# Decoder layer on 8 cores: the first norm's root applied to results and rope tables, and the projections of two plain heads in the first stage

## The diff under test

The bf16 copy of x now carries only the gain. The reciprocal root of a position is a column value (`rcol`, 128 positions on partitions) instead of a row on all partitions: the sums of squares are matmuls with one output column. V and z are multiplied by it when they leave PSUM, plain heads' K get it through the scale of the exponent (`rS`), plain heads' Q through a row `rrow`. For the MoBA heads the 12 rope tables are multiplied by it once, on GpSimd during the first attention phase, after a round trip of the root through HBM, and stored for later heads. Heads 8 and 9 (plain) come first. Their V and z are one projection of 264 columns, and K and Q of both (but for one K group and three Q slots) are made in the first stage. V is taken out of PSUM by VectorE instead of ScalarE. The mask matmul takes its weights from a broadcast column of the identity instead of `esel`.

```diff
-ORDER = [0, 1, 2, 3] + list(range(8, 16)) + [4, 5, 6, 7]
+ORDER = [8, 9, 0, 1, 2, 3] + list(range(10, 16)) + [4, 5, 6, 7]
...
+for _g in range(8):
+    PRO[4 * _g + 4] = [(0, 'K', _g)]
+    if _g < 6:
+        PRO[4 * _g + 6] = [(1, 'K', _g)]
+    if _g % 2 == 0:
+        PRO[4 * _g + 7] = [(0, 'Q', _g // 2)]
+PRO[33] = [(0, 'C', 0), (1, 'Q', 0)]
+PRO[34] = [(0, 'E', 0), (1, 'K', 6)]
+NPRO = 35
+SEQ1 = [('K', 7), ('Q', 1), ('Q', 2), ('Q', 3)]
...
     def sp_heads():
...
+                if p == 0:
+                    if k % 3 == 0 and k // 3 < 12:
+                        sp_table(k // 3)
+                    if k % 3 == 0 and 1 <= k // 3 < 13:
+                        sp_table_out(k // 3 - 1)
...
+    def pool_table(r):
...
+            t = cs[r % 2][:].rearrange("p (a b) -> p a b", a=2)
+            pool.tensor_tensor(out=t, in0=t, in1=rk[KTAB[r] % 2][:].unsqueeze(1).to_broadcast([128, 2, 512]), op=ALU.mult).then_inc(s_tsc, 1)
...
+    def pe_w(n):
...
+        for kc in range(KC):
+            ins = pe.matmul(ps[:, BANK[i], 0:264], lhsT=src[:, kc, c0:c0 + 128], rhs=wvz[:, kc, :], start=(kc == 0), stop=(kc == KC - 1))
+        ins.then_inc(s_unit, 1)
+
+    def pe_sums(n):
...
+            for k in range(8):
+                ins = pe.matmul(ps[:, (2, 7)[n % 2], n:n + 1], lhsT=sq[(2 * n + q) % 4][:, k, :], rhs=onesb[:, 0:1], start=(q + k == 0), stop=(q + k == 8))
...
-                ins = pe.matmul(ps[:, b + t, 0:SQ], lhsT=esel[:, blk * 128:blk * 128 + 128], rhs=maskT[p % 2][:, SQ * s:SQ * (s + 1)], start=False, stop=True)
+                ins = pe.matmul(ps[:, b + t, 0:SQ], lhsT=identb[:, blk:blk + 1].to_broadcast([128, 128]), rhs=maskT[p % 2][:, SQ * s:SQ * (s + 1)], start=False, stop=True)
...
-            act.activation(out=Pb[n % 3][:, 0, :], in_=ps[:, b, 0:SQ], func=AF.Exp, scale=SCALE, bias=fb[p % 2][:, k:k + 1])
+            act.activation(out=Pb[n % 3][:, 0, :], in_=ps[:, b, 0:SQ], func=AF.Exp, scale=rS[:, 2 * blk:2 * blk + 1], bias=fb[p % 2][:, k:k + 1])
...
-    def act_gain(n):
...
-        for kc in range(8):
-            ins = act.activation(out=xt[n % 4][:, kc, 0:w], in_=xt[n % 4][:, kc, 0:w], func=AF.Copy, scale=gain(G_ATTN, kc))
-        ins.then_inc(s_xgain, 1)
...
     def act_rstd(n):
...
+        act.activation(out=rcol[:, n:n + 1], in_=ps[:, (2, 7)[n % 2], n:n + 1], func=AF.Ln, scale=1.0 / D, bias=epsc[:]).then_inc(s_ln, 1)
         act.wait_ge(s_ln, n + 1)
+        act.activation(out=rcol[:, n:n + 1], in_=rcol[:, n:n + 1], func=AF.Exp, scale=-0.5).then_inc(s_rs, 1)
...
-        for kc in range(8, KC):
-            dve.scalar_tensor_tensor(out=xnT[:, kc, c0:c0 + w], in0=xt[n % 4][:, kc, 0:w], scalar=gain(G_ATTN, kc), in1=rs[n % 2][:, 0:w], op0=ALU.mult, op1=ALU.mult)
-
-        dve.wait_ge(s_xgain, n + 1)
-        dve.tensor_tensor(out=xnT[:, 0:8, c0:c0 + w], in0=xt[n % 4][:, 0:8, 0:w], in1=rs[n % 2][:, 0:w].unsqueeze(1).to_broadcast([128, 8, w]), op=ALU.mult).then_inc(s_xn, 1)
+        dve.tensor_tensor(out=src[:, 8 * q:8 * q + 8, c0:c0 + 128], in0=xp[SLOT[i]][:], in1=GAINSB(q).to_broadcast([128, 8, 128]), op=ALU.mult).then_inc(s_xn, 1)
+
+    def dve_vw(n):
...
+        dve.scalar_tensor_tensor(out=spz[:, :, n], in0=ps[:, b, 256:264], scalar=rcol[:, n:n + 1], in1=bfr[:], op0=ALU.mult, op1=ALU.add).then_inc(s_zb, 1)
+        dve.tensor_scalar(out=VV[:, :, 8192 + 128 * n:8192 + 128 * n + 128], in0=ps[:, b, 0:256].rearrange("p (a b) -> p a b", a=2),
+                          scalar1=rcol[:, n:n + 1], scalar2=None, op0=ALU.mult).then_inc(s_vw, 1)
```

More of the change, by code:

```diff
@@ L49 @@
 ROPE = [('K', 0), ('Q', 0), ('K', 1), ('K', 2), ('Q', 1), ('K', 3), ('K', 4), ('Q', 2), ('K', 5), ('K', 6), ('Q', 3), ('K', 7)]
-SEQ0 = "K0 V0 Q0 K1 V1 K2 V2 Q1 K3 V3 K4 V4 Q2 K5 V5 K6 V6 Q3 K7 V7 G0 T0 T1".split()
 SEQ = "K0 V0 Q0 K1 V1 K2 V2 Q1 K3 V3 K4 V4 Q2 K5 K6 V5 Q3 K7 V6 G0 V7 T0 T1".split()
-MEM_A = 5
-UNITS = []
-STEPS = {}
-for _p in range(NH):
-    seq = SEQ0 if _p == 0 else [u for u in SEQ if MOBA[_p] or u[0] not in 'GT']
+MEM_A = 6
+NT = 32
+PRO = {}
+for _g in range(8):
[8 more added lines that the diff above has]
+SEQ1 = [('K', 7), ('Q', 1), ('Q', 2), ('Q', 3)]
+UNITS = []
+for _n in range(NPRO):
+    if 1 <= _n <= NT:
+        UNITS.append((0, 'W', _n - 1))
+    UNITS += [u for u in PRO.get(_n, []) if u[1] in 'KQ']
+STEPS = {1: {}}
+_k = 1
+for _kind, _i in SEQ1:
+    UNITS.append((1, _kind, _i))
+    if _kind == 'K':
+        STEPS[1].setdefault(_k, []).append((_kind, _i, 0, None))
+        STEPS[1].setdefault(_k + 1, []).append((_kind, _i, 1, None))
+        _k += 4
+    else:
+        STEPS[1].setdefault(_k, []).append((_kind, _i, 2, None))
+        _k += 3
+for _p in range(2, NH):
+    seq = [u for u in SEQ if MOBA[_p] or u[0] not in 'GT']
     if _p == MEM_A:
@@ L91, with _slot @@
 LASTU = [max(i for i, u in enumerate(UNITS) if u[0] == p) + 1 for p in range(NH)]
[L93 to L105, removed]
+STAGE1 = UDONE(1, 'K', 6)
+PLAINK = [u for u in UNITS if u[1] == 'K' and not MOBA[u[0]]]
+PLAINQ = [u for u in UNITS if u[1] == 'Q' and not MOBA[u[0]]]
+KDONE = {u: i + 1 for i, u in enumerate(PLAINK)}
+QDONE = {u: i + 1 for i, u in enumerate(PLAINQ)}
+def _slot(i):
+    if i < 48:
+        return i % 8
+    return (8, 4, 8, 8)[(i - 48) // 4] + i % 4
+SLOT = [_slot(i) for i in range(2 * NT)]
+SLOTNO = [SLOT[:i].count(SLOT[i]) for i in range(2 * NT)]
+BEFORE = [max([k for k in range(i) if SLOT[k] == SLOT[i]], default=None) for i in range(2 * NT)]
+INIT = [('w', 0, 2), ('w', 1, 2), ('w', 0, 0), ('w', 1, 0), ('w', 0, 1), ('w', 1, 1)]
+STG = []
 for _p in range(NH - 2):
@@ L180, in build_program @@
     s_hin = [sem("hT_in%d" % i) for i in range(4)]
-    s_xt = [sem("xt_in%d" % i) for i in range(4)]
+    s_xs = [sem("x_in%d" % i) for i in range(12)]
+    s_first, s_stgc, s_rkout = sem("first_const_in"), sem("second_stage_in"), sem("rstd_out")
+    s_rr = [sem("rstd_row_in%d" % i) for i in range(4)]
+    s_rrk = [sem("rstd_keys_in%d" % i) for i in range(2)]
+    s_tin = [sem("table_in%d" % i) for i in range(2)]
+    s_tout = [sem("table_out%d" % i) for i in range(2)]
+    s_tsc = sem("table_scaled")
+    s_hsq, s_hsum, s_hln, s_hrs, s_xnh = (sem(n) for n in ("halo_sq", "halo_sum", "halo_ln", "halo_rstd", "halo_xn"))
+    s_vw, s_rS = sem("V_of_first_two"), sem("key_scale")
+    s_kk, s_qq = sem("plain_k"), sem("plain_q")
     s_cs = [sem("cs_in%d" % i) for i in range(2)]
@@ L185, in build_program @@
     s_mixout = [sem("mix_out%d" % i) for i in range(2)]
-    s_hback = [sem("h_back%d" % i) for i in range(16)]
+    hback = [(s_xs[c], 16 * SLOT.count(c)) for c in range(12)] + [(s_rr[i], 16) for i in range(4)]
     s_yout = sem("y_out")
@@ L268, in build_program @@
[L268 to L271, removed]
+    kT, qT, maskT = [kT0, kT1], [q0, q1], [m0, m1]
+    aG = [aX + 16448 * ((g + 1) // 2) + 16384 * (g // 2) for g in range(8)]
+    aSlot = [aG[6] + 4096 * i for i in range(4)] + [aG[7] + 4096 * i for i in range(4)] + [aCs, aCs + 4096, aStage, aStage + 4096]
@@ new lines, in build_program @@
+    xp = [over("xp%d" % i, [128, 8, 128], F32, aSlot[i]) for i in range(12)]
+    sq = [over("sq%d" % i, [128, 8, 128], BF16, (aK2, aK2 + 2048, aKbf, aEnd)[i]) for i in range(4)]
+    wvz = over("wvz", [128, KC, 264], BF16, aM)
+    wq0 = over("wq0", [128, KC, 128], BF16, aM + 8448)
+    trif = over("trif", [128, 128], F32, aM + 12544); order4 = over("order4", [128, 128], F32, aM + 13056)
+    assert aM + 13568 <= aDacc + 2064
+    wk0 = wvv
+    VSTEP = (aK1 + 8192 - aV0) // 2
+    VV = over("VV", [128, 2, VSTEP], BF16, aV0 - 16384)
@@ new lines, in build_program @@
+    assert aV0 - 16384 + 4 * VSTEP <= 229376
+    V = [VV[:, i, 8192:8192 + 4096].rearrange("p (t d) -> p t d", d=128) for i in range(2)]
+    stage2 = over("stage2", [128, 2048], F32, aCs)
+    xq = over("xq", [128, KC, 8], F32, aV0 + 256 * 25); wzf = over("wzf", [128, KC, 8], F32, aV0 + 256 * 27)
+    sqq = over("sqq", [128, KC, 8], BF16, aV0 + 256 * 29)
+    spz = Cc
+    Tb = over("Tb", [128, 2, 128], F32, aK2); Es = over("Es", [128, 8, 32], F32, aK2 + 1024)
+    rk = [over("rk0", [128, 512], F32, aKbf), over("rk1", [128, 512], F32, aK2 + 2048)]
@@ L351, in ws_cast, with sp_x @@
         e.wait_ge(s_wpool if WSENG[w] == 'pool' else s_wact, WSVAL[w])
[L354 to L358, removed]
-        else:
-            sp.dma_start(out=xt[n % 4][:, :, 0:128], in_=xr_d[7 * (n // 8) + n % 8 - 1].rearrange("p (k c) -> p k c", k=KC)).then_inc(s_xt[n % 4], 16)
+    def sp_x(i):
+        if SLOT[i] >= 8 and SLOTNO[i] == 0:
+            sp.wait_ge(s_wc, len(INIT))
+        if BEFORE[i] is not None:
+            sp.wait_ge(s_xn, BEFORE[i] + 1)
+            sp.wait_ge(s_sq, BEFORE[i] + 1)
+        sp.dma_start(out=xp[SLOT[i]][:].rearrange("p a b -> p (a b)"), in_=xr_d[i // 2, i % 2]).then_inc(s_xs[SLOT[i]], 16)
@@ new lines, in sp_init, with sp_rstd @@
+    def sp_init(j):
+        kind, a, b = INIT[j]
+        if j >= 2:
+            sp.wait_ge(s_wc, CASTNO[INIT[j - 2]])
```

(160 more changed lines are left out.)

342 lines of the change are left out of this document (165 added, 177 removed).

## What the kernel has to compute

```python
def rmsnorm(x, g):
    xf = x.astype(jnp.float32)
    y = xf * lax.rsqrt(jnp.mean(xf * xf, axis=-1, keepdims=True) + RMS_EPS)
    return (y * g.astype(jnp.float32)).astype(x.dtype)
...
        xn = rmsnorm(h, attn_norm_g[l])                # D_MODEL 2048, SEQ 4096
        proj = xn @ w_in[l]
        qa, ka, va, qf, kf, vf, zf = jnp.split(proj, splits, axis=-1)   # 8 + 8 heads of 128
        qa = rope(split_heads(qa, N_MOBA_HEADS), pos)
        ka = rope(split_heads(ka, N_MOBA_HEADS), pos)
        o_moba = moba_attention(qa, ka, va)            # own block, top 3 past blocks of 256
        log_f = jax.nn.log_sigmoid(zf.astype(jnp.float32) + b_f[l].astype(jnp.float32))
        o_fox = forgetting_attention(qf, kf, vf, log_f)  # "plain" heads: no rope, no mask
        mixed = jnp.concatenate([merge_heads(o_moba), merge_heads(o_fox)], axis=-1)
        h = h + mixed @ w_o[l]
        h = h + cross_attention(...)
        h = h + conv_ffn(...)
    return rmsnorm(h, final_norm_g)
```

## The kernel as it stood

| What | Value |
|---|---|
| Time, median of 3 | 2779.95 us (2775.96 to 3247.74) |
| Span of the profiled execution, slowest core | 2776.5 us (cores 2764.3 to 2776.5) |
| PE / DVE / ACT / POOL busy over the span | 95% / 51% / 46% / 20% |
| PE busy share from 40 to 200 us, by stretches of 40 us | 32.05, 31.78, 30.39, 30.04 us of 40 |
| Granted TensorE clock in these stretches | 0.91, 0.74, 0.87, 0.87; from 240 us on 1.00 |
| ACT busy in the same stretches | 36.49, 37.91, 38.76, 28.75 us of 40 |
| DMA from 40 to 160 us | 29.47 MB, mean 246 GB/s, the main queue's packets 81.9% of the engines' time |
| VectorE's running sum (one instruction for each attention step), 700 to 800 us | 42 steps in 100 us, PE busy all the time |

### Profiler output for the unedited kernel

How to read it: one execution, slowest core, us unless ns; L and a number is a source line. 1 busy time by engine, 2 the same in 40 slices (tenths; PEclk the granted TensorE clock), 3 DMA queues, 4 the chain that set the end, 5 groups by cost and what they waited for, 6 DMA issues and landing times.

```text
span 2776.5 us, 65715 instructions; the slowest of 8 cores (2764.3 to 2776.5 us)
## 1 busy us (share of the span) xinstructions
PE 2641.5 (95%) x24340; PEld 1975.4 (71%) x24340; DVE 1405.7 (51%) x2560; ACT 1274.9 (46%) x2391; POOL 557.1 (20%) x357
## 2 busy tenths in 40 slices
PE   4779999999999999999999999899999999999996
PEld 3567777777777777777777666588888888854442
DVE  5765665445344444356656721467677666720004
ACT  7973444455555555554434534544444444422211
POOL 1011221001001100012211057631111111124223
PEclk9889999999999999999999999999999999999998
DMA  8853322122112211033222475256444444454453
GB/s 247 248 148 104 103 88 84 50 80 95 50 51 80 81 45 39 29 107 107 91 92 76 131 271 175 73 167 210 152 152 151 145 147 152 136 190 174 180 197 140
DMA packets 82121, 349.81 MB, mean 126 GB/s; under 512 B 9744, under 2 KB 26384, under 8 KB 55184
## 3 DMA queue, kind: packets, MB, share of 16 engines
q1 hardware_dynamic: 81808, 345.60, 37.6%
HBM read 324.76 MB, written 20.81 MB: 124 GB/s over the span
## 4 chain that ended last, share of the span: by engine, by line
PE 89%; ACT 3%; DVE 3%; issue 3%; DMA 1%; SPq 1%; POOL 0%; ACTq 0%; DVEq 0%; POOLq 0%
PE ps L976 23%; PE ps L649 19%; PE ps L658 16%; PE ps L992 10%; PE ps L779 5%; PE ps L757 5%; PE ps L903 4%; PE ps L759 2%; ACT sb_xt L1099 2%; PE ps L786 1%; PE ps L1001 1%; PE ps L865 1%; PE ps L883 1%; DVE sb_h L1558 1%; DVE sb_dacc L1379 1%
## 5 line engine op out<-in xcount | busy, mean ns | idle before, releaser
L1379 DVE TENSOR_TENSOR sb_dacc<-sb_P,sb_dacc 128x516 f32<-128x516 bf16 x576 | 436.6, 758 | 340.1 <-ACT sb_P L1068 235.2
L658 PE MATMUL ps<-sb_wv,sb_xnT 128*128 128x128 bf16 x8192 | 507.1, 219 | 2.4 <-POOL sb_wv L524 2.3
L649 PE MATMUL ps<-sb_xnT,sb_wk 128*128 128x512 bf16 x2048 | 492.7, 382 | 2.2 <-DVE sb_xnT L1402 2.2
L658 PEld LDWEIGHTS ps<-sb_wv,sb_xnT 128*128 128x128 bf16 x8192 | 482.1, 98 | 16.3 <-issue 4.4
L649 PEld LDWEIGHTS ps<-sb_xnT,sb_wk 128*128 128x128 bf16 x2048 | 199.4, 98 | 194.8 <-issue 10.6
L1230 ACT ACTIVATE sb_y<-sb_t,sb_convb,sb_convw 128x512 f32<-128x512 f32 x176 | 143.3, 814 | 360.4 <-DVE sb_t L1527 360.2
L757 PE MATMUL ps<-sb_q,sb_kT 128*128 128x258 bf16 (+1 forms) x1280 | 272.8, 270 | 11.2 <-ACT sb_P L1062 6.5
L1062 ACT ACTIVATE sb_P<-ps 128x516 bf16<-128x516 f32 x288 | 172.3, 599 | 204.9 <-PE ps L759 185.0
L992 PE MATMUL ps<-sb_aT,sb_wd 128*128 128x512 bf16 x1232 | 266.1, 379 | 0.0
L779 PE MATMUL ps<-sb_P,sb_V 128*128 128x258 bf16 (+1 forms) x1280 | 242.9, 271 | 4.5 <-DVE sb_P L1350 3.9
L536 POOL TENSOR_TENSOR sb_cs<-sb_kbf,sb_cs 128x512 f32<-128x512 bf16 (+1 forms) x96 | 103.8, 1081 | 600.4 <-ACT sb_kbf L1031 586.2
(11 more groups left out here) (171 smaller groups left out, 3614.2 us busy)
## 6 DMA issues: line engine op xcount, KB each, us to landing
sb_ws<-wup SPq DMA_DIRECT2D x88, 1024.0 KB, 5.8
sb_stage<-wh SPq DMA_DIRECT2D x48, 1024.0 KB, 5.1
sb_ws<-wdn SPq DMA_DIRECT2D x64, 704.0 KB, 6.3
sb_cs<-csk SPq DMA_DIRECT2D x64, 512.0 KB, 3.4
sb_xt<-xr SPq DMA_DIRECT2D x28, 1024.0 KB, 7.5
sb_ws<-wo SPq DMA_DIRECT2D x16, 1024.0 KB, 6.4
sb_cs<-csq SPq DMA_DIRECT2D x32, 258.0 KB, 3.1
sb_hT<-xh SPq DMA_DIRECT2D x4, 2064.0 KB, 32.7
```

The costliest lines, as they stand in the source:

```text
L649: ins = pe.matmul(ps[:, BANK[i], 0:n], lhsT=w[:, kc, :], rhs=xnT[:, kc, c0:c0 + n], start=(kc == 0), stop=(kc == KC - 1))
L658: ins = pe.matmul(ps[:, BANK[i], 128 * t:128 * t + 128], lhsT=xnT[:, kc, c0:c0 + 128], rhs=wvv[:, kc, :], start=(kc == 0), stop=(kc == KC ...
L1379: dve.tensor_tensor(out=dacc[:], in0=P[:], in1=dacc[:], op=ALU.add).then_inc(s_da, 1)
```

## Measured

Slower: a run takes 4.3% more time than it did.

The changed kernel takes 2899.09 us (median of 5), the kernel before 2777.8 us beside it; the ratio is 1.0428, interval 1.0412 to 1.0443. The prediction was 2714 us, range 2675 to 2755. Times are medians over all runs; in some runs of every kernel the cores of one die were granted a lower clock and the run took longer, so each ratio and its interval compare only runs without this.

What follows compares the result with a forecast made beforehand. ScalarE was taken to bound the first stage, TensorE every later phase. The second phase working from 233 us instead of 315 gains 82 us; 8 and 8 us given back, net 66: 2714 us, range 2675 to 2755.

Steps and rivals of the forecast that it cites:

- The first stage's sum: Stage before attention: 131 us of TensorE work, 134 us of loads at 300 GB/s, start, low clock and tail; attention near 178 us.
- start: First stage: 22 us counted before the work, beside loads of 134 us, towards attention near 178 us.
- The tables' round trip: First attention phase: twelve tables, each 3.4 us in, 2.2 on GpSimd, 3.4 out, some 50 us; next head's weights behind them.
- the phase's own chain: First attention phase: 40 steps of two 475 ns exponents, 42 us with overhead, plus 6 us of leftover K and Q.
- V evictions on VectorE fit its idle half: Taking V out of PSUM on VectorE was claimed to fit its idle half; no time was given back for it.
- one more MoBA phase and two more rope projections: Given back: 8 us for one more attention phase with mask matmuls, 8 us for two more rope projections inside phases.
- The rival that was named: Tables and queue hold back weights, mask weights load slowly, clock stays low: three 30 us losses, 2800 us; no separate chance.
- the full work of the first phase: Kernel before: TensorE waits until about 223 us for the second head's weights; 40 steps of 2.4 us, 97 us, end near 315.
- V and z: First stage, TensorE: projection of 264 columns for 128, scaled from 56 ns, an estimated 56 us of the 131 us.

## Review

### Why the prediction was wrong

The main cause of the 4.3% is the store of the norm's roots to HBM in the first stage. It moves 2 KB, eight times, but as 512 pieces of 4 bytes; after the one that was looked at in detail the DMA moved about 20 GB/s for 12 us, and the x loads of the stage landed 21.1 us after their issue, for 10.1 with larger pieces. With the same stores cut into pieces of 16 bytes, and nothing else changed, the kernel took 2790.5 us in place of 2899.1 and attention began at 171.2 us in place of 271.7. Eight such stores of 4-byte pieces added to the kernel before, read by nobody, made it 81 us slower, at 2858.3 us.

- **The first stage's sum lacked one term, the store.** The stage was to end at 178 us, by loads at 300 GB/s and 131 us of TensorE work. It ended at 271.7 us. The roots' way through HBM was part of the change, but its cost in this stage stood neither in the sum nor in the rivals. With 16-byte pieces the stage ended at 171.2 us, TensorE busy in all of the time from 80 to 160 us. That this is near 178 is partly luck: the loads ran at 261 to 267 GB/s from 40 to 120 us, not at 300, but they had also run at 281 GB/s in the first 40 us, of which the forecast wrote off 22 as start. The low clock was a result too: 0.76 to 0.82 was granted from 40 to 240 us, while TensorE waited for x; with 16-byte pieces it was 1.00 from 80 to 160 us.
- **How the small pieces cost time.** Two ways show. The loads themselves become slow: with the eight stores added to the kernel before, where no x load waits for a store to land, the last x tile was multiplied 69 us later, at 261.8 us for 192.7. And SyncE, which issues the loads in order, waited 54.1 us for stores of the roots to land, where it waited 18.5 us with 16-byte pieces. The Trainium skill bears on this: its page "DMA: Bandwidth & Descriptors", under "Specifications", gives 512 bytes as the least transfer for full rate and says that smaller ones are a read-modify-write. The 4-byte runs agree that small pieces hurt. But with 16-byte pieces, also far below 512 bytes, the rate fell below 100 GB/s only for single slices of 2.5 us from 60 to 155 us, so size against that limit does not tell the cost here.
- **The tables' round trip was mis-sized.** Twelve rope tables, loaded, multiplied on GpSimd and stored, were to take about 50 us beside the first phase, so that the next head's weights arrive almost in time. They took 84 us, from 273.2 us, when the first was loaded, to 357.1, when the last was stored: 7 us each, and before the first the queue had waited 13.9 us for the last store of the roots to land (1.4 us with 16-byte pieces). The load of the roots' row (4 to 8 us) came behind the table's load and was not in the sum, the multiplication of 1024 elements took 2.4 us, and each store and load stood in one ordered queue. TensorE waited 29.7 us for the third head's K weights. With the tables left out the first phase took 55.1 us in place of 91.9: 37 us. The forecast had 55 us too, but with the tables; for the phase's own chain it had 48. The exponents, 566 ns for the 475 that were counted, would make up those 7 us: an estimate, 80 of them at 91 ns more.
- **"V evictions on VectorE fit its idle half" was wrong.** VectorE was idle enough on average (54 to 62 us busy in 100 while heads with block choice, MoBA, are projected), but its order put V behind the choice of blocks: TensorE waited for it up to 5.7 us at a time, 34.7 us in all, and after such a wait it worked at its lower clock, 1.2 GHz, for some microseconds. With V on ScalarE again phases 2 to 16 took 1317.0 us in place of 1364.7: 48 us. The forecast was 1304, with one more MoBA phase and two more rope projections; the other 13 us, about 1 us a phase, were not traced to a cause.
- **The rival that was named was half right.** It let three losses of 30 us make 2800 us. The first was that the tables and the ordered queue hold back the weights, which happened. The second, that the mask's weights from a broadcast column load slowly, did not: 274 ns a matmul in both kernels. The third was a low clock in a thin first phase; it was low there (0.54 from 320 to 360 us), but as a result of the wait for the weights. The rival missed the store, and its 2800 us fell 99 us short.
- **Small slips in the forecast's arithmetic.** In the kernel before, it let the full work of the first phase begin at 223 us and take 97, which is 320 us and not the 315 written; the phase ended at 318.6. V and z, scaled from 56 ns for 128 columns to 264, are 59 us and not 56. Neither bears on the outcome.
- **The sizes add up, with one reserve.** 100 us at the start of attention for the stores, 37 for the tables and 48 for V are 185 us; 2899 less 185 is 2714. The kernel with all three taken out (its MoBA queries and keys lack the root, and the order of the roots in a group is changed) took 2719.6 us, 2.1% below the kernel before (interval 1.8 to 2.4%). So the gain from the unloaded ScalarE and the shared x tiles was there, and the three losses outweighed it. The reserve: attention began at 271.7 us in the changed kernel, but at 256.1 and 248.4 us in the two kernels that keep the 4-byte stores and differ from it only behind the first stage. Against these the 16-byte pieces gained 85 and 77 us in the stage, not 100. The store is the largest of the three losses either way.

Open: whether the number of the pieces (512 for 128), their size or their neighbouring addresses in HBM clog the engines; the two runs change number and size together. Open too is why the clogged first stage varied by some 20 us between kernels that have it alike.

### What to carry to other kernels

Cost a DMA by its pieces as well as by its bytes, and look at what loads stand behind it: a store of 2 KB in 4-byte pieces in the middle of a stream of loads cost 10 us or more each time (81 us for eight in the kernel before, 109 in the changed one). When work moves to an engine "with room", look at what stands before it in that engine's order and who waits for the result, not at its busy share. And when a table or a weight is prepared in a shared ordered queue, count the round trip of each item, then put what the bound engine needs next ahead of it (no run here tried that order; leaving the tables out gave 37 us).

### What the runs showed of the hardware

- 512 pieces of 4 bytes, written to HBM from 128 partitions: some 460 pass in 2 us, each taking 9 ns in its record, and after them many of the loads' 4096-byte packets take 2 to 15 us, for 0.16 us in the median, for some 12 us. The DMA counts as 90% busy meanwhile, at 20 GB/s. Its busy share was no sign of bytes moved. With 128 pieces of 16 bytes for the same 2 KB the x loads landed after 10.1 us, for 21.1.
- The exponent of 258 columns took 566 ns with its scale read from a column of SBUF, and 475 ns with a constant scale, its bias a column in both.
- A stationary operand read as one column broadcast 128 times loaded like the contiguous one before: 97 ns for a weight load in both kernels.
- After a wait of 5.68 us TensorE was at the lower of its two clock levels, 1.2 GHz: 32 matmuls took 3.57 us, for 1.95 just before the wait, and the granted clock was 0.63 over the next 5 us and 1.00 in the 10 us after.
